# A table of the dense tokens' gates in DRAM, written by GpSimd with 256 accumulating indirect transfers

## The diff under test

The kernel gets a DRAM tensor `gate_scratch` of 128 x 128 x 256 numbers. GpSimd zeroes it in 32 transfers of 512 KB, paced by TensorE's blocks. VectorE computes for every dense token and pick the place of its gate in the table, and copies places and gates into buffers of their own. GpSimd then adds the gates into the table with 256 indirect transfers of 128 single elements, one for each pick and half of the tokens, in groups of 16; a group waits for the earlier groups of the same half. It waits for all of them at the end. Nothing reads the table, and the one-hot products are unchanged.

```diff
@@ -1570,12 +1570,18 @@
         lo = [wide_mem.sb(f"lo{u}", [P, KD, P], F32R) for u in range(2)]
         wide = lambda a: a[:].rearrange("p k n -> p (k n)")
         ring = Mem()
+        idx_g = ring.sb("idx_g", [P, 2, P], U32)
+        gates = ring.sb("gates", [P, 2, P])
         RT = ring.sb("RT", [P, 3, TP])
         act_h = [ring.sb(f"act_h{q}", [P, TP]) for q in range(2)]
         oh1 = [ring.sb(f"oh1_{s}", [P, 4, NK]) for s in range(2)]
         oh2 = [ring.sb(f"oh2_{s}", [P, 4, NK]) for s in range(2)]
         hs_dram = nc.dram_tensor("hs_scratch", [P, NBLK, 64], F32).ap()
         hs_rows = hs_dram.rearrange("p b (t o) -> (p b t) o", o=1)
+        g_dram = nc.dram_tensor("gate_scratch", [NBLK, P, TP], F32).ap()
+        g_rows = g_dram.rearrange("b p (t o) -> (b p t) o", o=1)
+        g_zeroed, g_listed = sem("g_zeroed"), sem("g_listed")
+        g_added = [sem(f"g_added{i}") for i in range(2)]
         v_rows = inp["v"].rearrange("a b d -> (a b) d")
 
         at = [(NBLK * TP)]
@@ -1595,6 +1601,7 @@
         idx_f = scratch(2, P)
         idx_u = scratch(2, P).bitcast(U32)
         tok_f = scratch(1)
+        idx_e = scratch(2, P)
         LATE = at[0]
         sc = scratch(3, NQ, NK)
         qpT = scratch(2, NT)
@@ -1661,6 +1668,12 @@
                           allow_small_or_imprecise_dtypes=True).then_inc(tok_ready, 1)
                 pool.memset(hflat[:, CLEAN:DIRTY], 1.0).then_inc(ones_set, 1)
                 pool.memset(acc_s[:], 0.0).then_inc(acc_zero, 1)
+                pool.wait_ge(acc_zero, 1)
+                for n in range(NBLK // 4):
+                    if n:
+                        pool.wait_ge(t_mm, 2 * n)
+                    pool.dma_start(g_dram[4 * n:4 * n + 4].rearrange("b p t -> p b t"),
+                                   acc_s[:].rearrange("p (b t) -> p b t", t=TP)).then_inc(g_zeroed, 16)
 
                 pool.wait_ge(idx_ready, 2)
                 pool.memset(hflat[:, DIRTY:LATE], 1.0).then_inc(ones_set, 1)
@@ -1670,7 +1683,18 @@
                 pool.dma_start(gate_s[64:128], picked[0:64, 2, 2, 64:128]).then_inc(idx_moved, 16)
                 pool.wait_ge(idx_moved, 48)
                 pool.wait_ge(rt_ready, 2)
+                pool.wait_ge(g_listed, 4)
                 pool.memset(hflat[:, LATE:NBLK * TP], 1.0).then_inc(ones_set, 1)
+                pool.wait_ge(g_zeroed, 16 * (NBLK // 4))
+                for g in range(PH):
+                    for i in range(2):
+                        if g:
+                            pool.wait_ge(g_added[i], 16 * TOPK * g)
+                        for j in range(TOPK * g, TOPK * g + TOPK):
+                            pool.indirect_dma_start(g_rows, bass.IndirectOffsetOnAxis(ap=idx_g[:, i, j:j + 1], axis=0),
+                                                    gates[:, i, j:j + 1], None, compute_op=ALU.add).then_inc(g_added[i], 16)
+                for i in range(2):
+                    pool.wait_ge(g_added[i], 16 * P)
 
             @block.scalar
             def _(act):
@@ -1912,6 +1936,13 @@
                 dve.tensor_copy(idx_v[0:64], idx_u[0:64, 0, 0:64])
                 dve.tensor_copy(idx_a[0:64], idx_u[0:64, 1, 0:64]).then_inc(idx_ready, 1)
                 low()
+                for i in range(2):
+                    link(dve.scalar_tensor_tensor(out=idx_e[:, i], in0=picked[:, i, 0], scalar=float(NK), in1=picked[:, i, 1],
+                                                  op0=ALU.mult, op1=ALU.add))
+                    link(dve.tensor_scalar(idx_e[:, i], idx_e[:, i], float(TP), tok_f, ALU.mult, ALU.add))
+                    if i:
+                        link(dve.tensor_single_scalar(idx_e[:, i], idx_e[:, i], float(P), ALU.add))
+                    dve.tensor_copy(idx_g[:, i], idx_e[:, i]).then_inc(g_listed, 1)
                 for i, (c0, w) in enumerate(PT):
                     if i == 0:
                         dve.wait_ge(e_out, 1)
@@ -1921,6 +1952,8 @@
                                       gsum[0:w, 1].unsqueeze(2).to_broadcast([w, PH, TOPK]), ALU.mult).then_inc(pk_ready, 1)
                 dve.wait_ge(pk_ready, 3)
                 dve.tensor_copy(gate_s[0:64], picked[0:64, 2, 2, 0:64]).then_inc(gate_ready, 1)
+                for i in range(2):
+                    dve.tensor_copy(gates[:, i], picked[:, i, 2]).then_inc(g_listed, 1)
                 while lows[0] < NQ + NA - ST + PICK_AT + 1:
                     low()
                 for i, (c0, w) in enumerate(PT[0:2]):
```

## The program it belongs to

```python
i1 = jnp.take_along_axis(si[:, :, 0], flat // PEER_TOPK, axis=-1)
i2 = jnp.take_along_axis(si[:, :, 1], flat % PEER_TOPK, axis=-1)
idx = i1 * N_KEYS + i2                       # N_KEYS = 128
gate = jax.nn.softmax(best, axis=-1)         # 8 heads x 16 experts a token
act = jax.nn.gelu(jnp.einsum('thkd,td->thk', u_tab[idx], xb), approximate=False)
coef = gate * act
return jnp.einsum('thk,thkd->td', coef, v_tab[idx])
```

## The kernel as it stood

| | |
|---|---|
| time, median of 2 runs | 1409.41 us (1407.32 to 1411.51) |
| span of the profiled execution, first to last instruction | 1405.5 us |
| mean granted TensorE clock | 0.943 |
| TensorE matmul / weight load busy | 92% / 82% |
| VectorE busy | 72% |
| ScalarE busy | 36% |
| GpSimd busy | 15% |
| HBM traffic | 207.44 MB read, 10.42 MB written |

### One profiled run, no edit

The page is one execution under the profiler, slowest core; times in us unless marked ns, Lnnn a source line. Parts: engine busy times, 40 slices in busy tenths (PEclk is TensorE's granted clock), DMA queues, the critical chain, the costliest instruction groups (busy, mean ns, idle before and its releaser), DMA issues. The chain is left out here.

```text
span 1405.5 us, 26492 instructions
## 1 busy us (share of the span) xinstructions
PE 1298.2 (92%) x9906; PEld 1148.7 (82%) x9906; DVE 1011.3 (72%) x1880; ACT 509.6 (36%) x859; POOL 213.3 (15%) x180
## 2 busy tenths in 40 slices
PE   6999875889888999999978999999999999999996
PEld 5988742678437999999978999999988888888885
DVE  4466687622434888989876888887865555799997
ACT  4432215221113344343432333332334444444444
POOL 1030111010000000000040000000027720155551
PEclk9999776995798999999999999999999999999999
DMA  6432110300215335554533444443456666799997
GB/s 222 136 119 76 60 70 17 152 4 2 94 38 169 116 115 169 150 158 149 159 120 105 126 129 126 125 127 113 127 168 202 193 193 194 226 378 381 383 394 253
DMA packets 62365, 219.18 MB, mean 156 GB/s; under 512 B 9168, under 2 KB 9728, under 8 KB 61248
## 3 DMA queue, kind: packets, MB, share of 16 engines
q1 hardware_dynamic: 48608, 180.10, 39.4%
q0 software_dynamic: 11360, 33.64, 6.4%
q10 hardware_dynamic: 2304, 4.20, 0.8%
HBM read 207.44 MB, written 10.42 MB: 155 GB/s over the span
## 5 line engine op out<-in xcount | busy, mean ns | idle before, releaser
L1634 ACT ACTIVATE hi<-raw 128x1024 fp32r<-128x1024 f32 x272 | 288.5, 1061 | 568.9 <-PE ph L1761 385.7
L1638 DVE TENSOR_TENSOR lo<-raw,hi 128x1024 fp32r<-128x1024 f32 x272 | 338.4, 1270 | 164.8 <-ACT hi L1634 148.9
L1757 PE MATMUL ph<-xh,hi 128*128 128x320 f32 x1152 | 351.0, 318 | 6.2 <-ACT hi L1634 6.2
L1758 PE MATMUL ph<-xl,hi 128*128 128x320 f32 x1152 | 343.4, 312 | 0.0
L1757 PEld LDWEIGHTS ph<-xh,hi 128*128 128x128 f32 x1152 | 219.7, 191 | 9.2 <-ACT hi L1634 6.5
L1758 PEld LDWEIGHTS ph<-xl,hi 128*128 128x128 f32 x1152 | 219.7, 191 | 0.0
L1761 PE MATMUL ph<-xh,lo 128*128 128x320 f32 x1152 | 194.0, 311 | 10.0 <-DVE lo L1638 10.0
L1761 PEld LDWEIGHTS ph<-xh,lo 128*128 128x128 f32 x1152 | 175.5, 189 | 11.6 <-DVE lo L1638 11.6
L2017 POOL DMA_INDIRECT vg<-in_v,idx_v x64 | 94.5, 1476 | 467.4 <-POOLq L1640 309.4
L2118 PE MATMUL acc<-hi,xh 128*128 128x512 f32 x512 | 137.0, 389 | 3.0 <-ACT hi L1634 3.0
L2118 PE MATMUL acc<-lo,xh 128*128 128x512 f32 x512 | 137.7, 391 | 0.0
(11 more groups left out here) (363 smaller groups left out, 1576.1 us busy)
## 6 DMA issues: line engine op xcount, KB each, us to landing
raw<-in_uT SPq DMA_DIRECT2D x128, 512.0 KB, 3.6
raw<-in_v SPq DMA_DIRECT2D x128, 512.0 KB, 4.1
wraw<-in_w_in SPq DMA_DIRECT2D x30, 512.0 KB, 3.7
raw<-in_w_q SPq DMA_DIRECT2D x16, 512.0 KB, 3.7
wo<-in_w_out SPq DMA_DIRECT2D x4, 1024.0 KB, 11.1
hs_scratch<-hs ACTq DMA_DIRECT2D x16, 256.0 KB, 2.0
sth<-in_state_h SPq DMA_DIRECT2D x1, 2048.0 KB, 8.0
out_hgrn_s<-stn SPq DMA_DIRECT2D x1, 2048.0 KB, 7.5
```

The lines of the kernel that those rows point to most:

```text
L1634: act.activation(wide(hi[slot]), wide(raw[r]), ACT.Copy).then_inc(t_hi, 1)
L1638: dve.tensor_tensor(wide(lo[slot]), wide(raw[r]), wide(hi[slot]), ALU.subtract).then_inc(t_lo, 1)
L1757: pe.matmul(o, hi[slot][:, c], xh[:, c], start=c == 0, stop=False)
L1758: pe.matmul(o, hi[slot][:, c], xl[:, c], start=False, stop=False)
```

## A guess before measuring

GpSimd's issuing of 256 transfers past the engines' common stop was taken as the bound: 48 us later stop, containing the 4 us memset delay, plus 2 us slower clock, 1409 + 50 = 1459 us, range 1430 to 1510.

## Timing with the edit

Slower: a run takes 15.0% more time than it did.

The changed kernel takes 1613.98 us (median of 2 runs, 1608.88 to 1619.08) against 1409.41 us: ratio 1.1498, 95% interval 1.1424 to 1.1572, or 205 us slower. The forecast was 1459 us, with 1510 us as the upper end of its range.

The account below looks back on a forecast made before the run.

Parts of the forecast that it names:

- the price of one transfer: GpSimd's 256 single-element transfers in the retrieval: 1.36 us each, taken from the 128-element gather, 349 us in all.
- The stop at the stage's end: Last 64 expert blocks: GpSimd's work is free within its 309.4 us wait; the stop comes about 48 us later.
- Landing: After the last transfer's issue near 1085 us: 3.9 us, as for the gather, so landed near 1089 us.
- The VectorE work beside GpSimd's large memset: Nine small VectorE operations; index-list copy caught by the memset earlier: 4 us more TensorE wait, contained in the later start.
- The restart of TensorE: After the common stop: some 2 us added for TensorE's slower clock after so long an idle.
- The rival named on the slow side: Accumulates landing slowly and holding up their groups of 16 would lengthen the kernel further; no separate size or chance given.
- The rival on the fast side: Accumulating scatters issued in under 1.19 us each all fit the 305 us left: 1414 us; no separate chance given.

## Afterwards

### Why the prediction was wrong

**The cause.** GpSimd issues the 256 adding transfers one after another and spends 1.72 us on each, with 0.30 us between them: 516.9 us in all, where the stage left about 305 us. The stage ends in a stop common to all engines, so the other engines stood still for some 213 us. With half of the transfers, which fit ahead of the stop, the kernel took 1413.47 us, ratio 1.0037 (0.9995 to 1.0079); nothing else in the change costs anything of that size.

**The step that failed: the price of one transfer.** The prediction took it from the nearest row, a gather of 128 single elements into SBUF: 1.36 us with the gap, 349 us for 256. They took 516.9 us, 168 us more, and that is the error. With the transfers storing instead of adding, the 256 took 366.9 us and the kernel 1477.71 us, so 150 of the 168 us are the add's. While every other engine stood still, an issue took GpSimd 1.55 us adding and 0.96 us storing. That the row was a gather was hardly a fault: undisturbed it took 0.94 us, 0.02 us less than the store.

**The other 18 us** are mostly collisions with VectorE beyond those that the forecast's price held. Inside the stage every second issue lasted about 2.25 us. 439.2 us busy less 256 x 1.55 us leaves 42 us of such delay; the same reckoning for storing, 284.9 - 256 x 0.96, leaves 39 us, so the add is hardly part of it. The gather's mean of 1.06 us had held 0.12 us, 30 us for 256, so 12 us were missing; store against gather, 0.02 us each, makes another 5 us. An issue is prolonged when it starts while VectorE subtracts the low half of the weights, by nearly what is left of that operation (0.71 us of 0.83); with 0.36 us left, the gather was delayed by 0.23 us. Exchanging the one-hots' tensor-scalar form for another left the kernel at 1613.62 us, so that form is not to blame. The Trainium skill, SBUF — State Buffer, section Who interferes with whom, says that a VectorE instruction with two SBUF inputs contends with a GpSimd instruction that reads SBUF; the traces agree for operations under way when an issue starts, since the product whose second input lies in PSUM delayed none of 61 issues (1.55 us). An operation of two SBUF inputs that began only inside an issue, the product with `act_h`, did not prolong it (1.55 us). No run took the low half away, so this cause rests on the pattern of the delays.

**The stop at the stage's end** was rightly read: before, GpSimd's first gather waited there 309.4 us for nothing of its own, and in the changed kernel TensorE's first product with `v` waits 216.00 us until GpSimd is through. Landing was rightly sized: from the last issue's end at 1239.70 us to ScalarE's next start at 1243.60 us pass 3.9 us.

**The VectorE work beside GpSimd's large memset** was expected to cost 4 us of TensorE's wait. A tensor-scalar operation was caught for 10.18 us where a copy had been caught for 8.10 us, and TensorE's wait for the low half grew from 6.89 to 12.07 us. From the retrieval's start to the last activation of the stage pass 618.7 us (410.80 to 1029.48), 615.0 us before (424.80 to 1039.77): 3.7 us.

**The restart of TensorE** was given 2 us, for a slower clock after the idle stretch. The slower clock is there, but the kernel before had as much of it behind its own stop. First the changed kernel, then the one before (length, busy us of each engine, granted clock, DMA share, GB/s):

```profile
1245.30:1248.60 3.30, 3.28 (x8) 2.62 (x9) 2.87 (x3) 1.34 (x2) 2.69 (x3) 0.50 0.57 176
```

```profile
1043.70:1047.10 3.40, 3.40 (x10) 2.62 (x9) 1.78 (x3) 0.26 (x1) 2.79 (x3) 0.50 0.89 278
```

So the term was nothing: from the stop to the end pass 363.5 us (1243.60 to 1607.1) against 364.6 us (1040.91 to 1405.5).

**The rival named on the slow side**, accumulates that land slowly and hold up their groups, did not happen: GpSimd's idle time among the 256 is only the 0.30 us gaps, 77.9 us. The rival on the fast side, issues short enough to fit all 256 ahead of the stop, needed under 1.19 us each with its gap (its 1414 us is 1409 + 4, so rather 1413); even the store takes 1.26 us undisturbed.

**The sum with what was measured**, for the profiled executions: 1405.5 us of before, 48.5 us for the stop as forecast (1040.5 to 1089), 168 us for the price of the transfers, less 14.0 us by which the retrieval began sooner (ahead of the change, and different from run to run) and less 1.1 us of the last stretch, make 1606.9 us; the span was 1607.1 us.

### What to carry to other kernels

Work put on an idle engine is free up to the next stop that all engines share: read how long that engine waits there, and divide it by the price of one issue. Take that price from the same kind of transfer: the plain gather's 0.94 us was 0.61 us short of the adding scatter's. Halving the elements saved only 0.14 of 1.55 us, so here fewer transfers would have helped, not smaller ones. A mean taken beside a busy engine holds that engine's collisions: look at single instructions in an undisturbed stretch first, then at how the collisions fall with the new length.

### What the runs showed of the hardware

- An adding indirect transfer kept GpSimd 1.55 us for 128 elements and 1.41 us for 64; a storing one 0.96 and 0.90 us. Between these two sizes GpSimd's time is mostly a price of the transfer.
- The adds also occupied the DMA engines more. With 128 elements their queue carried 52832 packets in the kernel that adds and 24160 in the one that stores, 112 more for each transfer; with 64 elements 36448 and 24160, 48 more. GpSimd's extra time fell only from 0.59 to 0.51 us with that, so it does not go by the packet. In a stretch with nothing else running, the DMA engines' busy share was 0.22 adding and 0.02 storing. From 1050 to 1230 us of the changed kernel, and from 1050 to 1100 us of the one that stores (length, busy us of each engine, granted clock, DMA share, GB/s):

```profile
1050.00:1230.00 180.00, 0.00 (x0) 0.00 (x0) 0.00 (x0) 0.00 (x0) 150.43 (x98) 0.50 0.22 0
```

```profile
1050.00:1100.00 50.00, 0.00 (x0) 0.00 (x0) 0.00 (x0) 0.00 (x0) 37.02 (x39) 0.50 0.02 0
```

- The DMA engines were idle in the later part of an adding issue. The one that ran from 1056.18 to 1057.73 us, and the gap behind it, in the same columns:

```profile
1056.18:1057.00 0.82, 0.00 (x0) 0.00 (x0) 0.00 (x0) 0.00 (x0) 0.82 (x1) 0.50 0.52 1
1057.00:1058.04 1.04, 0.00 (x0) 0.00 (x0) 0.00 (x0) 0.00 (x0) 0.74 (x2) 0.50 0.00 0
```

- So a lack of DMA engines does not look like what sets the 1.55 us; why GpSimd spends 0.59 us more on an add stays open.
- The same rows show TensorE's granted clock at 0.50 while it idles, its lower level of 1.2 GHz. It was still 0.50 from 1245.30 to 1248.60 us, when TensorE worked again; the kernel before was granted 0.50 from 1043.70 to 1047.10 us, and from the stop to the end the changed kernel took 1.1 us less.
- A memset of 13568 elements on GpSimd held a VectorE tensor-scalar operation of 128 elements for 10.18 us, while the operation of two tensor inputs just ahead of it, also beside the memset, took 0.28 us, as long as the same operation took behind the memset.
